# A decoder layer with retrieved experts on one core: 640 of 1032 tokens routed first, their gathered picks spread over the later stages of the other 392

## The chip, the core and the metric

One core of one Trainium2 chip runs the whole kernel. The metric is the device time of one execution in microseconds (us). The core has TensorE (PE, matrix products), VectorE (DVE), ScalarE (ACT), GpSimd (POOL) and SyncE (SP, which here only issues transfers); 16 DMA engines move data between main memory and the on-chip memory, SBUF. PSUM is the small memory into which PE writes, in 8 banks.

## What is computed

The input is a prompt of 1024 tokens and 8 sample tokens, 1024 channels each, all in f32. A layer normalises the rows, runs two branches (retention and differential attention), merges them behind sigmoid gates, adds the result to the input, and then adds for each token a weighted sum over 128 retrieved experts out of 16384:

```
z = rms_norm(x, g_mix)
m = sigmoid(z @ w_ga) * (r_out @ w_br_ret) + sigmoid(z @ w_gb) * (a_out @ w_br_att)
h = x + m @ w_out
z2 = rms_norm(h, g_ffn)
# per token: 8 heads, two halves of a query against 128 sub-keys each, top 16 of the sums
ids, gate = route(z2 @ w_query, sub_keys)
act = gelu(einsum('thkd,td->thk', expert_u[ids], z2), approximate=False) * gate
y = rms_norm(h + einsum('thk,thkd->td', act, expert_v[ids]), g_final)
```

## The kernel before, in words

Tokens are cut into 8 prompt tiles of 128 rows (t = 0 to 7) and one tile of the 8 sample tokens. The kernel is a row of stages, each a block in which every engine has its own program written out by hand, with semaphores between them; between blocks all engines meet. The stages are: norm; retention over the 8 tiles; the projection of attention; attention (`attention_phase`, L657: 32 steps, one tile and head each, a chain from PE to DVE to ACT to DVE to PE); the sample tokens against their states and cached pages (`sample_phase`, L853); the merge (`merge_phase`, L1107: 8 blocks of output channels by 3 blocks of 344 tokens, 28 matmuls each); the residual and second norm (`residual_phase`, L1183: tile by tile); routing (`routing_phase`, L1325: head by head over all 9 tiles, DVE finds the top 16); the gates (`gate_phase`, L1644); the experts (`expert_phase`, L1854) and the last norm.

The experts are done in two ways at once. Of the **dense** tokens, the last 512 prompt tokens, PE computes all 16384 experts, in 128 chunks `n` of 128 experts: `hidden` (L1959, U of the chunk times z2), a gelu on ACT, the product with the gate matrix of the chunk (`weigh`, L2006) and `values` (L1972, four chunks at a time), which DVE adds into `accT` (L2012, L2015). The gate matrix is made in `gate_phase`: per step of 8 tokens DVE compares an iota with the indices of the picks (two one-hot tensors, L1700; of every fourth step ACT makes the second), POOL multiplies one by the gates (L1689), PE multiplies the two (L1723), ACT copies the product to a staging buffer (L1744), and SP stores 8 MB per tile to `gate_scratch`. Of the **look-up** tokens, the first 512 prompt tokens and the 8 sample tokens, only the picked experts are computed. A pick `k` of a tile is one gather (`Lookup.gather`, L1799, issued by POOL: 128 rows of U and V together, 8 KB each), a dot on DVE (`dot`, L1807), a gelu on ACT for two picks at once (`weigh`, L1815), and an add on DVE (`add`, L1838). Two picks are a batch; the dots of a batch go ahead of the adds of the batch before. 4 tiles by 128 picks and 8 picks of the sample tokens make 520 picks, in 9 slots, all in the expert stage, after each `weigh(n)`:

```
for n in range(NK):
    weigh(n)
    ...
    look.on_dve(...)
```

Of the kernel before, what the change touches and what calls it, by code (L numbers as in the profile page):

```python
# [13 lines left out]
ds = bass.ds  # L14
# [8 lines left out]
TB = T // 3  # L23
BLOCKS = [(b * TB, (b + 1) * TB) for b in range(3)]
# [17 lines left out]
LT = NT // 2  # L42
DT = NT - LT
LOOK, DENSE = LT * P, DT * P
NKS = P // NS

# [14 lines left out]
class Scope(ExitStack):  # L61
# [21 lines left out]
    def block(self):  # L83
        for s in self.sems:
            self.nc.gpsimd.sem_inc(s, ONE)
        self.nc.all_engine_barrier()
        self.callback(self.zero)
        return self.enter_context(self.nc.Block())


def build(nc, a, stop=99):
    top = ExitStack()
    with top:
        def sb(name, shape, dt=F32, ctx=top):
            return ctx.enter_context(nc.sbuf_tensor(name, shape, dt))

        def sem(name, ctx=top):
            return ctx.enter_context(nc.semaphore(name))

        h_dram = nc.dram_tensor("h_scratch", [T, D], F32, kind="Internal").ap()  # L100
        g_dram = nc.dram_tensor("gate_scratch", [NK, P, DENSE], F32, kind="Internal").ap()
# [4 lines left out]
        ident = sb("ident", [P, P])  # L106
        lam = sb("lam", [P, 1])

        left = ExitStack()
        zT = sb("zT", [P, KD, T], ctx=left)  # L110
        with ExitStack() as mid:
            rT = sb("rT", [P, KD, T], ctx=mid)
            aT = sb("aT", [P, AH, T], ctx=mid)
            with ExitStack() as branches:

                s_rqk = sb("s_rqk", [NS, 2 * RH * RDK], ctx=branches)
                s_rv = sb("s_rv", [NS, RH * RDV], ctx=branches)
                s_aqk = sb("s_aqk", [NS, 2 * AH * 2 * ADQ], ctx=branches)
                s_av = sb("s_av", [NS, AH * ADV], ctx=branches)
                with Scope(nc) as ret:  # L120

                    w_ret = sb("w_ret", [P, KD, WR], ctx=ret)
                    w_ret_in = [ret.queue_sem(f"w_ret_loaded{b}") for b in range(WR // BANK)]
                    ret.callback(ret.zero)
                    norm_phase(nc, a, ps, ident, zT, lam, w_ret, w_ret_in)
                    retention_phase(nc, a, ps, ident, zT, rT, s_rqk, s_rv, w_ret, w_ret_in)
                with ExitStack() as att:
                    QT = sb("QT", [P, AH, SEQ], ctx=att)
                    KT = sb("KT", [P, AH, SEQ], ctx=att)
                    VA = sb("VA", [P, NT, AH * ADV], ctx=att)  # L130
                    if stop >= 3:
                        attention_projection(nc, a, ps, ident, zT, QT, KT, VA, s_aqk, s_av)
                    if stop >= 4:
                        attention_phase(nc, a, ps, ident, QT, KT, VA, aT, lam)
                if stop >= 5:
                    sample_phase(nc, a, ps, ident, s_rqk, s_rv, s_aqk, s_av, rT, aT, lam)
            if stop >= 6:
                mT = sb("mT", [P, KD, T], ctx=mid)
                w_out = sb("w_out", [P, KD, D], ctx=mid)
                merge_phase(nc, a, ps, zT, rT, aT, mT, w_out)  # L140
                residual_phase(nc, a, ps, ident, mT, w_out, h_dram, zT)
        z2T = zT
        if stop >= 7:
            def keep_right(name, shape, dt=F32):
                return top.enter_context(nc.sbuf_tensor(name, shape, dt, side="right"))

            ids = keep_right("expert_ids", [P, LT, PICKS], U32)
            ids_s = keep_right("expert_ids_sample", [P, PH], U32)
            gates = keep_right("pick_gates", [P, NT + 1, PH, TOPK])
            gates_s = keep_right("pick_gates_sample", [P, PH])  # L150
            with ExitStack() as route:
                gT = sb("gT", [P, DENSE], ctx=route)
                iT = sb("iT", [P, DENSE], ctx=route)
                jT = sb("jT", [P, DENSE], ctx=route)
                routing_phase(nc, a, ps, ident, z2T, gT, iT, jT, gates, ids, gates_s, ids_s, gs_dram, is_dram)
                gate_phase(nc, a, ps, gT, iT, jT, g_dram)
            expert_phase(nc, a, ps, ident, z2T, g_dram, gates, ids, gates_s, ids_s, h_dram, top, left)


def norm_rows(nc, name, ctx, ps, ident, zT, src, gain_cols, const_ready, consts, extra, after):  # L160

    def sb(n, shape):
        return ctx.enter_context(nc.sbuf_tensor(f"{name}_{n}", shape, F32))

    def sem(n):
        return ctx.sem(f"{name}_{n}")

    x = sb("x", [P, 2, D])
# [2045 lines left out]
```

## Time and profile before

| | |
|---|---|
| runs | 3: median 4112.89 us (4111.35 to 4115.78) |
| the profiled execution | 4099.47 us, span 4097.8 us, mean granted clock 0.924 |
| busy over the span | PE 3600.6 us (88%), DVE 2494.7 (61%), POOL 1142.8 (28%), ACT 565.0 (14%) |
| moved | 844.08 MB, mean 206 GB/s |
| gathers' queue | 553.68 MB in 77440 packets |

The profile is of one execution. Stages follow each other without overlap, so a table of the span by stages tells what each costs, and a busy share only means something inside its stage. A busy time of PE is that of the matrix products as modelled; an f32 product appears as two matmuls.

### The profile page before, as it was taken

Reading aid. Unit: us, or ns where it says so; the run is one execution under the profiler, and the core shown is the slowest. Engines: PE = TensorE matmul, PEld = TensorE weight load, DVE = VectorE, ACT = ScalarE, POOL = GpSimd, SP = SyncE. Lnnn points to the kernel's source line nnn. Section 1 sums busy time; section 2 is a strip of 40 time slices with the busy share of each in tenths; the row PEclk is TensorE's granted clock in tenths of the full one; section 3 lists DMA queues with packets and bytes.
Section 4 is the critical chain, followed back from the end, with each engine's and each line's share of the span. In section 5 each row is a group of like instructions: output and inputs, shape, how many; then the busy total and the mean of one; then the engine's idle time right before and its main releaser. Section 6 shows DMA issues by size and latency. Waiting matters only on the chain. (4 is left out here: it accounts for less than half of the span.)

```text
span 4097.8 us, 33029 instructions
## 1 busy us (share of the span) xinstructions
PE 3600.6 (88%) x10499; PEld 1869.7 (46%) x10499; DVE 2494.7 (61%) x5014; ACT 565.0 (14%) x1109; POOL 1142.8 (28%) x746
## 2 busy tenths in 40 slices
PE   5998989977999989880664799999999999999994
PEld 3553435533666536550663344444444444444442
DVE  2221116620000126998993788888888888888886
ACT  2110113300000011110773000000000000000001
POOL 0000000001000001333773444444444444444441
PEclk9999995877999999995887899999999999999997
DMA  4001000054010011000255999999999999999994
GB/s 136 0 0 68 26 16 1 1 165 159 36 36 36 31 62 41 26 15 0 82 162 193 417 396 401 395 395 400 398 400 400 398 397 396 401 394 399 400 385 176
DMA packets 250099, 844.08 MB, mean 206 GB/s; under 512 B 23098, under 2 KB 114122, under 8 KB 182146
## 3 DMA queue, kind: packets, MB, share of 16 engines
q0 software_dynamic: 77440, 553.68, 33.8%
q1 hardware_dynamic: 163154, 276.41, 19.1%
q10 hardware_dynamic: 9392, 12.62, 0.9%
q8 instruction: 54, 0.88, 0.1%
q14 instruction: 59, 0.48, 0.0%
HBM read 791.68 MB, written 50.96 MB: 206 GB/s over the span
## 5 line engine op out<-in xcount | busy, mean ns | idle before, releaser
L1799 POOL DMA_INDIRECT lk_rows<-in_expert_uv,expert_ids x512 | 795.3, 1553 | 982.1 <-DVE sums_and_z_rows L1838 864.5
L1959 PE MATMUL ps<-z_dense,ex_u 128*128 128x512 f32 x2048 | 890.8, 596 | 26.0 <-DVE ex_a L2006 15.1
L1972 PE MATMUL ps<-ex_a,ex_v 128*128 128x512 f32 x2048 | 894.9, 595 | 12.5 <-DVE accT L2015 6.3
L1838 DVE SCALAR_TENSOR_TENSOR sums_and_z_rows<-lk_rows,lk_weights,sums_and_z_rows 128x1024 f32<-128x1024 f32 x515 | 661.8, 1285 | 38.9
L1959 PEld LDWEIGHTS ps<-z_dense,ex_u 128*128 128x128 f32 x2048 | 391.3, 191 | 520.0 <-issue 508.1
L1972 PEld LDWEIGHTS ps<-ex_a,ex_v 128*128 128x128 f32 x2048 | 387.5, 190 | 514.8 <-issue 469.5
L1807 DVE SCALAR_TENSOR_TENSOR lk_rows<-lk_rows,sums_and_z_rows 128x1024 f32<-128x1024 f32 x520 | 614.8, 1218 | 11.3 <-DMA lk_rows<-in_expert_uv,expert_ids 11.2
L1176 DVE TENSOR_TENSOR mg_products<-mg_gates,ps 128x688 f32<-128x688 f32 x24 | 20.9, 871 | 367.8 <-ACT mg_gates L1166 367.8
L1453 PE MATMUL ps<-zT,rt_wq 128*128 128x344 f32 x768 | 234.0, 468 | 9.0 <-DMA rt_wq<-in_w_query 9.0
L2006 DVE TENSOR_TENSOR ex_a<-ps,ex_gates 128x512 f32<-128x512 f32 x128 | 88.6, 692 | 247.7 <-ACT ps L1987 244.9
L1154 PE MATMUL ps<-zT,mg_w 128*128 128x344 f32 x768 | 228.0, 455 | 11.8 <-DMA mg_w<-in_w_merge 11.8
L1723 PE MATMUL ps<-ga_onehot_i,ga_onehot_j 128*128 128x128 f32 x1024 | 159.0, 323 | 87.9 <-DVE ga_onehot_j L1700 87.3
L363 PE MATMUL ps<-w_ret,ret_z_tile 128*128 128x512 f32 x512 | 226.5, 599 | 9.5 <-POOL ret_z_tile L349 9.5
L1815 ACT ACTIVATE lk_weights<-lk_weights 128x2 f32<-128x2 f32 x260 | 53.2, 205 | 1217.9 <-DVE lk_rows L1807 1217.9
L1723 PEld LDWEIGHTS ps<-ga_onehot_i,ga_onehot_j 128*128 128x128 f32 x1024 | 148.4, 232 | 98.7 <-issue 58.8
L1453 PEld LDWEIGHTS ps<-zT,rt_wq 128*128 128x128 f32 x768 | 150.3, 197 | 90.2 <-issue 9.9
L1689 POOL TENSOR_TENSOR ga_onehot_i<-ga_onehot_i,gT 128x1024 f32<-128x1024 f32 x64 | 171.7, 2692 | 65.2 <-DVE ga_onehot_i L1700 65.2
L1154 PEld LDWEIGHTS ps<-zT,mg_w 128*128 128x128 f32 x768 | 146.9, 191 | 88.7 <-issue 13.3
L571 PE MATMUL ps<-ap_w,ap_z_tile 128*128 128x512 f32 x384 | 168.6, 599 | 16.9 <-DMA ap_w<-in_w_att 13.5
L2015 DVE TENSOR_TENSOR accT<-accT,ps 128x512 f32<-128x512 f32 x248 | 168.7, 680 | 19.2 <-PE ps L1972 19.2
L1700 DVE TENSOR_TENSOR ga_onehot_i<-ga_iota,iT 128x1024 f32<-128x1024 f32 x64 | 156.3, 2461 | 9.4 <-POOL ga_iota L1685 9.4
L363 PEld LDWEIGHTS ps<-w_ret,ret_z_tile 128*128 128x128 f32 x512 | 97.2, 192 | 124.0 <-issue 123.0
(288 smaller groups left out, 3091.6 us busy)
## 6 DMA issues: line engine op xcount, KB each, us to landing
ex_u<-in_expert_uT SPq DMA_DIRECT2D x128, 512.0 KB, 9.0
ex_v<-in_expert_v SPq DMA_DIRECT2D x128, 512.0 KB, 11.0
gate_scratch<-ga_stage SPq DMA_DIRECT2D x4, 8192.0 KB, 30.4
ex_gates<-gate_scratch SPq DMA_DIRECT2D x128, 256.0 KB, 11.6
mg_w<-in_w_merge SPq DMA_DIRECT2D x8, 1792.0 KB, 7.2
w_ret<-in_w_ret SPq DMA_DIRECT2D x4, 2048.0 KB, 18.2
sa_key_pages<-in_cache_kT SPq DMA_DIRECT2D x32, 256.0 KB, 3.2
sa_value_pages<-in_cache_v POOLq DMA_DIRECT2D x32, 256.0 KB, 3.2
```

The lines of the kernel that those rows point to most:

```text
L363: last = nc.tensor.matmul(ps[0:rows, b, :], lhs(c), W[:, c, b * BANK:(b + 1) * BANK], start=(c == 0), stop=(c == KD - 1))
L571: last = nc.tensor.matmul(ps[0:rows, 3 * u + b, :], lhs(c), W[:, c, b * BANK:(b + 1) * BANK], start=(c == 0), stop=(c == KD - 1))
L1154: last = nc.tensor.matmul(ps[:, 4 * s + bank, 0:TB], w[:, u, n, :], x[:, c, lo:hi], start=(c == 0), stop=(c == cnt - 1))
L1453: last = nc.tensor.matmul(ps[:, 3 * c + b, 0:TB], wq[:, c, k, :], z2T[:, k, lo:hi], start=(k == 0), stop=(k == KD - 1))
L1689: nc.gpsimd.tensor_tensor(oi[:, s, :, :], oi[:, s, :, :], gT[:, ds(col, GT)].unsqueeze(2).to_broadcast([P, GT, NK]), ALU.mult).then_inc(we ...
L1723: last = nc.tensor.matmul(ps[:, 2 * s + k // 4, (k % 4) * NK:(k % 4 + 1) * NK], oj[:, SLOT[s], k, :], oi[:, s, k, :], start=True, stop=True)
L1799: pool.indirect_dma_start(out=self.slot[:, s, :], out_offset=None, in_=self.a["expert_uv"], in_offset=bass.IndirectOffsetOnAxis(ap=index, ...
L1807: self.nc.vector.scalar_tensor_tensor(out=u, in0=u, scalar=1.0, in1=self.rows[:, t + 1, :], op0=ALU.mult, op1=ALU.mult, accum_out=self.w[: ...
L1838: self.nc.vector.scalar_tensor_tensor(out=total, in0=v, scalar=w, in1=total, op0=ALU.mult, op1=ALU.add).then_inc(self.added, 1)
L1959: last = nc.tensor.matmul(ps[:, n % 2, :], U[:, n % UB, k, :], zD[:, k, :], start=(k == 0), stop=(k == KD - 1))
L1972: last = nc.tensor.matmul(ps[:, 2 + m % 2, :], V[:, s, m * P:(m + 1) * P], A[:, s, :], start=(c == 0), stop=(c == GC - 1))
L2015: nc.vector.tensor_tensor(accT[:, m, :], accT[:, m, :], ps[:, 2 + m % 2, :], ALU.add).then_inc(f_added, 1)
```

## The change

Five tiles (640 tokens) are looked up and three (384 tokens) are dense. The kernel is run in two halves: half A is tiles 0 to 4, half B tiles 5 to 7 and the 8 sample tokens (392 columns). Norm, retention and the projection are done for all tokens as before. Then come attention, merge, residual and routing of A; then attention, sample tokens, merge, residual and routing of B, the gates and the experts. The picks of A run beside the stages of B: `on_pool`, `on_dve` and `on_act` of `Lookup` stand in the programs of the engines there. There are 5 by 128 and 8 = 648 picks, 324 batches: 12 in attention B (1 a step), 20 in the sample stage (2 for each sample token and 4 behind), 56 in merge B (7 a step, 8 steps), 8 in residual B, none in routing B, 24 in the gates (8 after each tile) and 204 in the experts. Slots go from 9 to 8.

With it go smaller edits. The gain `g_ffn` is applied to rows, and the rows of z2 go to memory and come back as the other operand of the dots (`open_tile`); the adds start from the rows of h and their sums are stored (`store_tile`). The stage that turned z2 into rows, between gates and experts, is gone, as is the copying of a tile's columns by POOL ahead of matmuls. The gates of the picks are applied by ACT (one gelu and two copies a batch) and no longer by DVE. The merge weights, `w_query`, the sub-keys and `w_out` are loaded once for each half; `w_out` is loaded at the start of the residual stage, no longer during the merge. The state of the sample tokens comes in two alternating buffers of 0.5 MB. In the gates DVE makes both one-hot tensors of every step, from an iota that lies in PSUM; there are 3 sets of them and one staging buffer, so a tile's first copy waits for the store of the tile before. Loops are written out, and SBUF is placed at fixed addresses.

```diff
-LT = NT // 2
+LT = 5
...
-    SLOTS = 9
+    SLOTS = 8
...
+        attention_phase(nc, a, ps, ident, mem, A, ATT_A, KT, VA, lam, None)
+        merge_phase(nc, a, ps, mem, A, MERGE_A, None)
+        residual_phase(nc, a, ps, ident, mem, A, RES_A, h_dram, z_dram, None)
+        routing_phase(nc, a, ps, ident, mem, A, ROUTE_A, look, None, gs_dram, is_dram)
+
+        attention_phase(nc, a, ps, ident, mem, B, ATT_B, KT, VA, lam, look)
+        sample_phase(nc, a, ps, ident, mem, B, s_rqk, s_rv, s_aqk, s_av, lam, look)
+        merge_phase(nc, a, ps, mem, B, MERGE_B, look)
+        residual_phase(nc, a, ps, ident, mem, B, RES_B, h_dram, z_dram, look)
...
+        gate_phase(nc, a, ps, mem, picks, g_dram, look)
...
+        expert_phase(nc, a, ps, mem, B, g_dram, accT, look)
```

The new functions, as they stand in the changed kernel:

```
    def on_dve(self, dve, count=1):
        for b in range(self.dve_at, min(self.dve_at + count, self.batches)):
            for n in self.of(b):
                self.dot(dve, n)
            if b:
                self.adds(dve, b - 1)
            self.dve_at = b + 1

    def on_pool(self, pool, count):
        end = self.BATCH * (self.dve_at_of_pool() + count - 1) + self.SLOTS
        for n in range(self.gathered, min(end, len(self.steps))):
            self.gather(pool, n)
            self.gathered = n + 1
...
    def dot(self, dve, n):
        ...
        dve.wait_ge(self.landed[s], 16 * (n // self.SLOTS + 1))
        ...
    def add(self, dve, n):
        ...
        dve.wait_ge(self.weighed, ONE + n // self.BATCH + 1)
        ...
    def gather(self, pool, n):
        ...
        if n >= self.SLOTS:
            pool.wait_ge(self.added, ONE + n - self.SLOTS + 1)
        ...
            # merge_phase on DVE
            for n, (k, b) in enumerate(steps):
                s, (lo, hi) = n % 2, half.blocks[b]
                if look:
                    look.on_dve(dve, PER)
                dve.wait_ge(gated, ONE + n + 1)
...
            # gate_phase on DVE
            for n in steps:
                s, col = n % SETS, n * GT
                if n >= SETS:
                    dve.wait_ge(done, ONE + n - SETS + 1)
                onehots(oi[:, s, :, :], iT, col, hot_i)
                onehots(oj[:, s, :, :], jT, col, hot_j)
                if n % PER == PER - 1:
                    look.on_dve(dve, BETWEEN)
...
            # gate_phase on ACT
                if tile and local == 0:
                    act.wait_ge(out, ONE + 16 * tile)
                nc.scalar.activation(stage[:, :, local:local + GT].rearrange("p i t -> p t i"),
                                     ps[:, 2 * s:2 * s + 2, :].rearrange("p b (t i) -> p (b t) i", i=NK),
                                     ACT.Copy).then_inc(kept, 1)
```

How it moves instructions is seen at two places. The first is DVE in the merge: `mg_products` and `mT` are the gated products and their sum, `lk_` are the picks. Before:

```order
L1176 TENSOR_TENSOR mg_products<-mg_gates,ps 128x688
L1179 ISA
L1179 TENSOR_TENSOR mT<-mg_products 128x344
L1176 TENSOR_TENSOR mg_products<-mg_gates,ps 128x688
L1179 ISA
```

Merge B of the changed kernel:

```order
L208 SCALAR_TENSOR_TENSOR lk_rows,lk_weights<-lk_rows,lk_z_rows 128x1024 x2
L239 SCALAR_TENSOR_TENSOR lk_sums<-lk_rows,lk_weights,lk_sums 128x1024 x2
L1331 TENSOR_TENSOR mgB_products<-mgB_gates,ps 128x784
L1334 TENSOR_TENSOR mT_B<-mgB_products 128x392
L208 SCALAR_TENSOR_TENSOR lk_rows,lk_weights<-lk_rows,lk_z_rows 128x1024 x2
L239 SCALAR_TENSOR_TENSOR lk_sums<-lk_rows,lk_weights,lk_sums 128x1024 x2
```

Between two steps of the merge stand seven such pairs, two dots and two adds each; two of them are shown.

The second is the gates, on DVE around the end of a tile (`ga_onehot_i` and `ga_onehot_j` are the one-hot tensors). Before, one tile follows the other:

```order
L1700 TENSOR_TENSOR ga_onehot_i<-ga_iota,iT 128x1024
L1700 ISA
L1700 TENSOR_TENSOR ga_onehot_j<-ga_iota,jT 128x1024
L1700 ISA
L1700 TENSOR_TENSOR ga_onehot_i<-ga_iota,iT 128x1024
```

In the changed kernel the first operand lies in PSUM, and behind the last pair of a tile come the picks of 8 batches:

```order
L1849 TENSOR_TENSOR ga_onehot_j<-ps,jT 128x1024
L1849 TENSOR_TENSOR ga_onehot_i<-ps,iT 128x1024
L1849 TENSOR_TENSOR ga_onehot_j<-ps,jT 128x1024
L208 SCALAR_TENSOR_TENSOR lk_rows,lk_weights<-lk_rows,lk_z_rows 128x1024 x2
L239 SCALAR_TENSOR_TENSOR lk_sums<-lk_rows,lk_weights,lk_sums 128x1024 x2
```

The one-hot tensors of the next tile now stand behind 16 dots and 16 adds.

## Rows read from the trace of the kernel before

**Rows 1.** Busy time by stretch: us, PE, PEld, DVE, ACT, POOL, clock, DMA, GB/s.

```profile
596.00:719.00 123.00, 111.68 (x267) 61.17 (x268) 71.29 (x198) 38.79 (x107) 0.00 (x0) 0.51 0.01 1
719.00:812.00 93.00, 86.26 (x358) 52.65 (x356) 62.45 (x111) 37.74 (x63) 0.00 (x0) 0.85 0.00 1
812.00:829.00 17.00, 5.10 (x32) 4.86 (x32) 12.09 (x20) 1.66 (x3) 0.00 (x0) 0.78 0.00 1
829.00:985.00 156.00, 112.40 (x347) 46.44 (x347) 25.54 (x70) 4.26 (x8) 22.57 (x35) 0.76 0.53 162
985.00:1389.00 404.00, 390.79 (x1344) 256.35 (x1344) 33.31 (x48) 23.01 (x28) 0.56 (x1) 0.98 0.12 47
1389.00:1533.00 144.00, 134.46 (x360) 59.71 (x360) 29.89 (x45) 22.45 (x35) 8.34 (x12) 0.96 0.18 59
1533.00:1558.00 25.00, 20.31 (x70) 13.20 (x71) 0.25 (x3) 2.55 (x5) 0.24 (x2) 0.83 0.30 106
1558.00:1907.00 349.00, 255.62 (x988) 172.04 (x986) 327.36 (x1901) 37.40 (x76) 109.26 (x94) 0.87 0.07 20
1907.00:1939.00 32.00, 3.08 (x12) 2.29 (x12) 23.83 (x10) 2.96 (x4) 10.43 (x3) 0.50 0.01 1
1939.00:2224.00 285.00, 165.06 (x1064) 154.23 (x1064) 237.93 (x120) 175.76 (x213) 173.24 (x67) 0.79 0.42 118
2224.00:4060.00 1836.00, 1775.72 (x4096) 778.80 (x4096) 1521.87 (x2204) 128.68 (x389) 808.27 (x520) 0.98 0.98 389
```

**Rows 2.** The same view, two stretches inside the expert stage.

```profile
2232.00:2332.00 100.00, 75.78 (x160) 32.56 (x159) 71.27 (x104) 7.14 (x22) 41.96 (x28) 0.87 1.02 417
2432.00:3432.00 1000.00, 996.26 (x2311) 437.19 (x2309) 847.27 (x1227) 71.43 (x216) 450.27 (x289) 1.00 1.00 398
```

**Rows 3.** Page, costliest groups: busy us, mean ns, idle before, releaser.

```profile
L1959 PE MATMUL ps<-z_dense,ex_u 128*128 128x512 f32 x2048 | 890.8, 596 | 26.0 <-DVE ex_a L2006 15.1
L1972 PE MATMUL ps<-ex_a,ex_v 128*128 128x512 f32 x2048 | 894.9, 595 | 12.5 <-DVE accT L2015 6.3
L1807 DVE SCALAR_TENSOR_TENSOR lk_rows<-lk_rows,sums_and_z_rows 128x1024 f32<-128x1024 f32 x520 | 614.8, 1218 | 11.3 <-DMA lk_rows<-in_expert_uv,expert_ids 11.2
L1838 DVE SCALAR_TENSOR_TENSOR sums_and_z_rows<-lk_rows,lk_weights,sums_and_z_rows 128x1024 f32<-128x1024 f32 x515 | 661.8, 1285 | 38.9
L2006 DVE TENSOR_TENSOR ex_a<-ps,ex_gates 128x512 f32<-128x512 f32 x128 | 88.6, 692 | 247.7 <-ACT ps L1987 244.9
L2015 DVE TENSOR_TENSOR accT<-accT,ps 128x512 f32<-128x512 f32 x248 | 168.7, 680 | 19.2 <-PE ps L1972 19.2
```

**Rows 4.** DMA issues in the stretch 2432 to 3432: count, KB, us to landing.

```profile
ex_gates<-gate_scratch SPq DMA_DIRECT2D x72, 256.0 KB, 11.5
lk_rows<-in_expert_uv,expert_ids POOLq DMA_INDIRECT x289, 10.2
```

**Rows 5.** Groups by line, merge stage, DVE.

```profile
L1176 DVE TENSOR_TENSOR mg_products<-mg_gates,ps 128x688 f32<-128x688 f32 x24 | 20.9, 871 | 367.8 <-ACT mg_gates L1166 367.8
L1179 DVE TENSOR_TENSOR mT<-mg_products 128x344 f32 x24 | 12.4, 517 | 3.6 <-DVE mg_products L1176 1.3
```

**Rows 6.** Page, DMA issues: count, KB each, us to landing.

```profile
gate_scratch<-ga_stage SPq DMA_DIRECT2D x4, 8192.0 KB, 30.4
mg_w<-in_w_merge SPq DMA_DIRECT2D x8, 1792.0 KB, 7.2
```

**Rows 7.** Timeline of the gates, DVE and POOL: start us, us.

```profile
2004.49 2.91 DVE L1700 TENSOR_TENSOR ga_onehot_i<-ga_iota,iT 128x1024 f32<-128x1024 f32 x1
...
2007.33 1.21 DVE L1700 TENSOR_TENSOR ga_onehot_j<-ga_iota,jT 128x1024 f32<-128x1024 f32 x1
...
2007.65 2.64 POOL L1689 TENSOR_TENSOR ga_onehot_i<-ga_onehot_i,gT 128x1024 f32<-128x1024 f32 x1 [1.33 <-DVE ga_onehot_i L1700]
```

**Rows 8.** Line L1284: count, ns (min/median/max), first and last start.

```profile
L1284 DVE TENSOR_TENSOR rs_h<-rs_x,ps x9: 1209/1221/1222, 1406.3 to 1522.3; 128x1024 f32<-128x1024 f32 x8, 8x1024 f32<-8x1024 f32 x1
```

More of the change, by code:

```diff
@@ L478, in _ @@
             tile_rotate(0)
-            with dve.Fori(0, NT - 1) as t:
+            for t in range(NT - 1):
                 chunk(t)
@@ L509, in _ @@
             keep_v(0, P, v[:, :])
-            with act.Fori(0, NT - 1) as t:
+            for t in range(NT - 1):
                 chunk(t)
@@ L563, in _, with project @@
         def _(pe):
-            def project(t, u, rows, lhs, first=False):
-                if not first:
+            def project(t, rows=P):
+                u, z = t % 2, halves[t].columns(halves[t].z, t, rows)
+                if t >= 2:
                     pe.wait_ge(rotated, ONE + t - 1)
@@ L683, in attention_phase @@
         SC = float(ADQ) ** -0.5
-        steps = [(t, h) for t in range(NT) for h in range(AH)]
+        steps = [(first + m, h) for m in range(M) for h in range(AH)]
         N = len(steps)
@@ L994, in _ @@
             pe.wait_ge(r_norm, ONE + 1)
[L995 to L996 removed]
+            for part in range(2):
+                last = nc.tensor.transpose(ps[:, 7, part * J:(part + 1) * J], rn[:, part * P:(part + 1) * P],
                                            ident[0:J, 0:J])
@@ L1257, in _, with product @@
+                if look:
+                    look.on_act(act, 2)
+            keep(*tiles[-1])
+            for u in range(2):
+                act.wait_ge(out[u], ONE + 16 * sum(v == u for i, v, it, t, lo, rows in tiles))
         @block.tensor
         def _(pe):
-            def product(it, u, rows):
-                pe.wait_ge(m_in[u], ONE + it + 1)
-                pe.wait_ge(added[u], ONE + it)
+            def product(i, u, it, t, lo, rows):
+                m = half.columns(half.m, t, rows)
+                if it:
+                    pe.wait_ge(added[u], ONE + it)
@@ L1275, in _ @@
-            with_previous(product, turn)(pe)
+                                               z[0:rows, u, c * P:(c + 1) * P], ident[0:rows, 0:rows])
+                last.then_inc(turned[u], 1)
+            product(*tiles[0])
+            for tile, following in zip(tiles, tiles[1:]):
+                product(*following)
+                turn(*tile)
+            turn(*tiles[-1])
         @block.vector
         def _(dve):
-            def add(it, u, rows):
+            dve.wait_ge(s_gain, ONE + 16)
@@ L1476, in _ @@
             scores(0, 1)
-            with pe.Fori(1, PH) as h:
+            for h in range(1, PH):
                 queries(h, 0)
@@ L1613, in _ @@
             head(0, True)
-            with dve.Fori(1, PH) as h:
+            for h in range(1, PH):
                 head(h, False)
```

1569 lines of the change are left out of this document (756 added, 813 removed).

## Prediction

> **What bounds the kernel now.** I read the stages first, then the inside of the largest, then the prices of single operations. In the table by stretch [rows 1] each stage has another limit. In attention (596 to 829) no engine is full: DVE works 71 of 123 us and 62 of 93, and PE has a clock of 0.51 in the first part. The merge (985 to 1389) is PE's, 390.79 of 404 us, and so is the residual stage, 134.46 of 144. Routing's heads (1558 to 1907) are DVE's, 327.36 of 349. In the gates (1939 to 2224) DVE works 238 of 285 us and POOL 173. The experts take 1836 us, with PE busy 1775.72 and the DMA share at 0.98.
>
> Which of the two bounds the experts is read from two stretches [rows 2]. Over 1000 us in the middle PE is busy 996 us at a clock of 1.00 and DMA moves 398 GB/s. 72 chunks pass in it [rows 4], 13.89 us each; the matmuls alone are (890.8 + 894.9) / 128 = 13.95 us a chunk [rows 3]. So PE sets the pace, and 398 is what is asked for: two loads of 0.524 MB, a gate chunk of 0.262 and 289 / 72 = 4.01 gathers of 1.049 MB are 5.52 MB in 13.89 us. In the first 100 us PE is busy only 75.78 us while DMA moves 417 GB/s: there DMA is the limit. It stands only 5% behind PE. That margin is what the change spends.
>
> **Prices.** A pick costs DVE a dot of 1.218 us and an add of 1.285 [rows 3], 2.50 us, and DMA 1.049 MB, at 417 GB/s 2.51 us [rows 2]. Work on f32 columns scales with their number: 384/512 for dense work, 640/1032 and 392/1032 for the halves.
>
> **Edits with one answer.** Norm to projection stay at 596 us: only copies by POOL go there. ACT's two added copies a batch lie on an engine that is busy 129 of 1836 us [rows 1]. The stage of z2 rows goes; it was part of the 285 us of the gates' stretch. Rows of z2 and h that are loaded and sums that are stored, 15 transfers of 0.524 MB, are 19 us of DMA at 417 GB/s [rows 2], spread over all of half B; I charge nothing, and where DMA is full (merge B, experts) they cost up to that. The loads of cached values go from POOL's queue to SP's, behind loads of states that wait for a buffer; that lies in the bounds of the sample stage.
>
> **Half A.** Its first five attention tiles take 123 us, and the end of the stage 17 [rows 1]: 140. Merge A is PE's: 404 x 640/1032 = 251, and 265 if the idle 13 us do not shrink; I take 262. Residual A is 144 / 9 = 16 us a tile, 80, and the 4 MB of `w_out` are now awaited. 1.75 MB of merge weights land in 7.2 us [rows 6], so they take some 17, of which the first half must be there: 88 to 97, I take 95. Routing A scales with tiles, (25 + 349 + 32) x 5/9 = 226, or, if its start and end of 57 us are fixed, 57 + 194 = 251. The end is DVE work over all tiles, the start a load and a first product: 245. A ends at 596 + 742 = 1338.
>
> **Half B, where the picks stand.** They are in DVE's program, so what DVE is waited for there waits for them too.
> - Attention B: 93 + 17 = 110 us if its 24 picks (60 us) hide, 170 if none does. DVE is twice in the chain of each step, and the picks stand between two steps; 12 steps of 7.75 become some 11.5: 155.
> - Sample tokens: DMA moved 162 GB/s for 156 us, 25 MB, and gets 42 MB more: 161 us at 417 GB/s. With all 100 us of picks in series it is 256. The picks sit in the loop over the tokens, whose loads they compete with, and few in the end of the stage: 205.
> - Merge B: PE needs 391 x 392/1032 = 148 us. 112 picks are 280 us of DVE, its own products 33.3 x 392/1032 = 13 [rows 5]: 293. DMA has 117.4 MB of gathers and 14.7 of weights, 317 us at 417 GB/s, 332 at 398. I take 317; PE is half idle.
> - Residual B: 4 tiles of 16 us and 14 for `w_out`, 78, or 118 with 16 picks in series. The picks stand behind a tile's second norm while PE has the next tile, but the load meets the gathers: 103.
> - Routing B has no picks: 180 to 57 + 155 = 212, as in A: 208.
> - Gates: what bounds a step before is seen in the timeline [rows 7]. A one-hot of DVE takes 2.91 us beside POOL's product and 1.21 without, and POOL's takes 2.64. DVE operations with one operand in PSUM last 1.209 to 1.222 us [rows 8]; none was seen stretched. So a step is POOL's 2.7 us, 48 are 130. If DVE is still held, it is 2.91 + 1.21 = 4.12, 198. The 48 picks (120 us) stand in series: the one-hots of the next tile are behind them. A store of 8 MB takes 30.4 us [rows 6], and 16 gathers ask DMA for 40 us meanwhile. I estimate that the store ends some 20 us behind the picks. Three sets give the next tile 8 us of that, so two tiles lose some 15 each; the last store costs 25. With 10 at the start: 315. Between 265 (stores hidden) and 383 (DVE held).
> - Experts: PE needs 13.95 x 0.75 = 10.46 us a chunk. DVE has 408 / 128 = 3.19 picks, 8.0 us, and (0.692 + 2 x 0.680) x 0.75 = 1.5 [rows 3]: 9.5. DMA has 1.049 + 0.197 + 3.19 x 1.049 = 4.59 MB, at 417 GB/s 11.0 us. So DMA takes the lead over PE: 128 x 11.0 = 1408. Outside the chunks there were 1836 - 128 x 13.89 = 58 us; the slots are filled already and the z2 rows are gone, so 40: 1448. At 398 GB/s it is 11.53 and 1516, at PE's pace 1379.
>
> The last norm stays at 38. **Sum:** 1338 + 155 + 205 + 317 + 103 + 208 + 315 + 1448 + 38 = 4127, against a span of 4097.8: +29. The experts give 388 us back, and the stages ahead cost 417 more, since 240 picks that hid beside PE are now mostly paid. The profiled execution took 4099.47, and the runs' median is 13 above it, so I forecast 4112.89 + 29 = 4142.
>
> On DMA a rule speaks against the change. The Trainium skill, "DMA: Bandwidth & Descriptors", Specifications, gives main memory's limit for one core as some 358 GB/s and the ceiling on the SBUF side as 435. By 358 a chunk would take 12.8 us and merge B 369, some 4430 in all. The trace disagrees: 398 GB/s were held for 1000 us [rows 2]. By 435 a chunk would take 10.55.
>
> **Rivals.**
> 1. *DVE's idle time takes the picks* (faster). In attention, with the sample tokens and in the residual stage of B I charge 45 + 44 + 25 us above the lower bounds, and 50 for stores in the gates. If all these 164 us hide, the time is 3978; with half of them, as I would take it, 4060. It decides from 37 us on. For it: DVE works only 25.54 of 156 us with the sample tokens and 29.89 of 144 in the residual stage [rows 1]. Against: DVE works in order, and a pick holds back what stands behind it.
> 2. *DMA carries more than 417 GB/s* (faster). Then experts run at PE's 10.46 and merge B at DVE's 293: 4142 - 69 - 24 = 4049. It decides from some 426 GB/s on, where both give 37 us. For it: 417 was measured with much waiting on one load [rows 2]; against: no stretch of the rows shows more.
> 3. *DVE is still held by POOL, or DMA stays at 398* (slower by more). The first adds 68 us in the gates, the second 68 in the experts and 15 in the merge: 4210 to 4293; one and a part of the other 4225. For the first: three of the four operands are where they were. For the second: 398 was held far longer than 417 [rows 2]. Against both: the row of an operand in PSUM [rows 8], and that PE, not DMA, set the 398.
> 4. *PE's clock falls in the experts.* Where PE waited for DMA, the mean clock was 0.87, part of the time at 1.2 instead of 2.4 GHz; where it did not, 1.00 [rows 2]. PE would now wait 0.5 us in 11. At 0.87 a chunk takes 12.0 us: +131, 4273. Against: the waits are short. The Trainium skill, "TensorE: Matmul & The Clock Gate", Part 1, has the low clock as the state after idle and the high one as what activity earns; that agrees with both stretches, and it does not say which one this chunk will be like.
> 5. *Main memory holds DMA at some 358 GB/s*: 4430, as above.
>
> **How the numbers follow.** Forecast 0.47, rival 1 0.22, rival 2 0.08, rival 3 0.15, rival 4 0.06, rival 5 0.02. A measurement of this kernel can tell some 0.2% from no change, 8 us. The forecast's own range is 4085 to 4210, from the bounds of routing, merge and one of the four stages; of its 0.47 I put 0.03 below 4105, 0.05 within 8 us of 4113 and 0.39 above. So faster is 0.22 + 0.08 + 0.03 = 0.33, same 0.05, slower 0.39 + 0.15 + 0.06 + 0.02 = 0.62. The range 4040 to 4275 takes in the middle of rivals 1 and 2 and most of 3 and 4.
>
> **What would show it.** A begins B at 1338: attention B from there. In merge B PE is busy about half, DVE over 90%, DMA near 417 GB/s. In the gates one-hots of 1.2 us, and idle DVE at the start of a tile that waits for PE, behind ACT, behind the store. In the experts a chunk of 11.0 us, PE some 95% busy with waits for `ex_u`, `ex_v` or DVE, and DMA at 417. It is wrong if the experts take under 1400 us (rival 2) or over 1500 (3, 4), or if the stages of B from attention to gates take under 1200 us together instead of 1303 (rival 1).

## The result, and the profile after

The changed kernel takes 4206.96 us (4 runs, 4201.97 to 4212.0), against 4112.12 (4 runs) for the kernel before: ratio 1.024, 95% interval 1.0206 to 1.0273. It is slower, as forecast, but by 95 us and not by 29, so the forecast of the sign held and that of the size didn't. The profiled execution of the changed kernel took 4203.96 us with a span of 4202.1.

The busy time by stretch, as in [rows 1], of the changed kernel: us, PE, PEld, DVE, ACT, POOL, clock, DMA share, GB/s. From above: attention A, merge A, residual A, routing A, attention B, sample tokens, merge B, residual B, routing B, gates, experts.

```profile
586.00:715.00 129.00, 113.93 (x294) 65.21 (x295) 75.06 (x200) 40.42 (x108) 0.00 (x0) 0.51 0.01 1
715.00:975.00 260.00, 244.62 (x900) 172.28 (x898) 22.80 (x35) 12.55 (x17) 0.00 (x0) 0.97 0.15 57
975.00:1070.00 95.00, 75.67 (x200) 35.81 (x200) 14.12 (x20) 12.71 (x21) 0.00 (x0) 0.90 0.36 133
1070.00:1310.00 240.00, 163.90 (x672) 119.78 (x672) 202.99 (x1141) 25.52 (x50) 75.41 (x100) 0.84 0.13 40
1310.00:1455.00 145.00, 117.41 (x360) 70.97 (x360) 122.40 (x191) 74.24 (x122) 40.91 (x32) 0.64 0.60 225
1455.00:1712.00 257.00, 120.57 (x348) 47.81 (x347) 121.49 (x192) 23.04 (x72) 72.13 (x43) 0.69 0.73 262
1712.00:2032.00 320.00, 163.65 (x448) 91.83 (x448) 281.23 (x352) 65.37 (x192) 196.65 (x115) 0.75 1.01 415
2032.00:2142.00 110.00, 60.69 (x160) 25.19 (x160) 49.15 (x64) 23.97 (x48) 27.16 (x16) 0.78 0.63 235
2142.00:2335.00 193.00, 116.87 (x393) 69.34 (x393) 165.56 (x950) 20.67 (x53) 63.86 (x100) 0.77 0.16 50
2335.00:2655.00 320.00, 104.59 (x768) 99.13 (x768) 227.86 (x241) 109.90 (x121) 166.41 (x97) 0.67 0.65 236
2655.00:4165.00 1510.00, 1378.35 (x4096) 797.01 (x4096) 1162.23 (x1610) 187.50 (x740) 650.54 (x420) 0.96 0.97 389
```

Beside the forecast, in us:

| | forecast | after | off |
|---|---|---|---|
| start of attention B | 1338 | 1310 | -28 |
| attention B | 155 | 145 | -10 |
| sample tokens | 205 | 257 | +52 |
| merge B | 317 | 320 | +3 |
| residual B | 103 | 110 | +7 |
| routing B | 208 | 193 | -15 |
| gates | 315 | 320 | +5 |
| experts | 1448 | 1510 | +62 |
| last norm | 38 | 37 | -1 |

The sum of the last column is 75, and 4127 + 75 = 4202. Two terms carry the miss: the sample tokens and the experts, 114 us together. The other seven come to 39 us below the forecast and hide a third of it.

**The experts.** DMA is the fullest resource, as forecast, but it does not run at 417 GB/s. First 1000 us from the middle in the same view, which answer to [rows 2]; then DMA in that stretch (queue of the gathers with its share of 16 engines; issues with count, KB, us to landing), which answer to [rows 4].

```profile
2955.00:3955.00 1000.00, 928.47 (x2785) 538.46 (x2784) 791.16 (x1097) 127.54 (x504) 442.08 (x283) 0.97 0.99 401
```

```profile
q0 software_dynamic: 40558, 292.23, 71.7%
ex_u<-in_expert_uT SPq DMA_DIRECT2D x87, 512.0 KB, 14.3
ex_gates<-gate_scratch SPq DMA_DIRECT2D x87, 192.0 KB, 8.2
lk_rows<-in_expert_uv,lk_ids POOLq DMA_INDIRECT x277, 12.0
```

87 chunks in 1000 us are 11.49 us each, and DMA moves 401 GB/s. PE is busy 928 us of 1000 and waits for most of the rest. The waits of that stretch, in us in total, times, and the longest:

```profile
POOL lk_rows L198 <- DVE lk_sums L239: 523.6, 140, 17.4
DVE accT L2011 <- PE ps L1976: 176.8, 43, 12.2
PE ps L1963 <- DMA ex_u<-in_expert_uT: 61.2, 21, 4.9
DVE lk_rows L208 <- DMA lk_rows<-in_expert_uv,lk_ids: 16.6, 12, 3.8
```

PE waits 61 us for `ex_u`; DVE 177 us for PE's `values`, and 17 us for rows; POOL, 524 us for DVE's adds, which free slots. Against [rows 3], the page of the changed kernel has PE's main wait at DMA now, and DVE waits a little more for rows; the store of a gate tile has gone from 30.4 us to 68.0 ([rows 6] has the former), and a chunk of U from 9.0 us to 14.3. The first line below is of the page before, the others are of the changed kernel's:

```profile
ex_u<-in_expert_uT SPq DMA_DIRECT2D x128, 512.0 KB, 9.0
L1963 PE MATMUL ps<-zT_B,ex_u 128*128 128x384 f32 x2048 | 716.0, 511 | 171.5 <-DMA ex_u<-in_expert_uT 171.5
L208 DVE SCALAR_TENSOR_TENSOR lk_rows<-lk_rows,lk_z_rows 128x1024 f32<-128x1024 f32 x648 | 772.6, 1223 | 62.3 <-DMA lk_rows<-in_expert_uv,lk_ids 57.6
gate_scratch<-ga_stage SPq DMA_DIRECT2D x3, 8192.0 KB, 68.0
```

**The sample tokens.** DMA's share there is 0.73, so it isn't full. The waits of DVE and PE in 1455 to 1712:

```profile
DVE sa_k_masked L1185 <- DMA sa_state<-in_state: 44.0, 4, 11.5
DVE sa_q_padded L1246 <- PE ps L1169: 40.5, 1, 40.5
DVE sa_state L1207 <- DMA sa_state<-in_state: 19.5, 2, 10.2
PE ps L1136 <- DMA sa_key_pages<-in_cache_kT: 89.6, 7, 27.8
```

DVE waits 63 us for states, PE 90 us for keys. What they stand in is seen in the timeline of one token (start us, us; SPq is SP's queue):

```profile
1524.75 0.39 SPq L1048 DMA_DIRECT2D sa_state<-in_state  x1
1525.91 6.28 SPq L1057 DMA_DIRECT2D sa_key_pages<-in_cache_kT  x4
1534.43 0.47 DVE L1185 TENSOR_SCALAR sa_k_masked<-s_rqk,ident 8x512 f32<-8x512 f32 x1 [11.49 <-DMA sa_state<-in_state]
1537.81 5.62 PE L1136 MATMUL ps<-sa_key_pages,sa_att_q_padded 128*64 128x512 f32 x8 [11.17 <-DMA sa_key_pages<-in_cache_kT]
1543.36 1.91 PE L1119 MATMUL ps<-sa_state,sa_q_padded 128*32 128x256 f32 x8
1545.30 0.38 SPq L1048 DMA_DIRECT2D sa_state<-in_state  x1
```

SP issues a state when the read of two tokens earlier (L1119) has freed its buffer, the keys behind it. The state lands 9.7 us later, the keys 11.9. PE multiplies the keys (5.6 us), then reads the state of the token before (1.9), and only then the next state is issued: 1524.75 to 1545.30, 20.6 us for a token. It is a ring of latencies in which DMA is idle for part of the time and picks come in between.

**The gates** came within 5 us of the forecast, and both things that it named are seen: the one-hots aren't stretched, and each of the first two stores costs ACT 32 us (count and ns min/median/max first, then waits):

```profile
L1849 DVE TENSOR_TENSOR ga_onehot_i<-ps,iT x48: 1211/1215/1225, 2340.9 to 2578.7; 128x1024 f32<-128x1024 f32 x48
L1836 POOL TENSOR_TENSOR ga_onehot_i<-ga_onehot_i,gT x48: 1887/1897/1902, 2342.2 to 2580.0; 128x1024 f32<-128x1024 f32 x48
```

```profile
ACT ga_stage L1882 <- DMA gate_scratch<-ga_stage: 64.4, 2, 32.5
DVE ga_onehot_i L1849 <- PE ps L1871: 44.8, 5, 21.2
```

That the sum is so near is partly luck. POOL's product took 1.90 us and not 2.64, so that the 48 steps took 109 us where 130 were forecast. The rest took more: 129 us for the picks (forecast 120), 45 of idle DVE behind the first two stores (30), 30 behind the last one (25).

### The profile page after: what moved, and what is told of

Read it like the earlier page. It is cut to its first block and busy times, and to the rows that moved or that the text cites. A ratio compares the mean times of both kernels' runs of the same rounds, so it can differ in the third digit from the quotient of the medians.

```text
span 4202.1 us, 32255 instructions
## 1 busy us (share of the span) xinstructions
PE 3194.1 (76%) x10192; PEld 1860.9 (44%) x10192; DVE 2589.5 (62%) x5283; ACT 670.5 (16%) x1711; POOL 1294.6 (31%) x930
## 5 line engine op out<-in xcount | busy, mean ns | idle before, releaser
L198 POOL DMA_INDIRECT lk_rows<-in_expert_uv,lk_ids x640 | 1031.6, 1612 | 1369.3 <-DVE lk_sums L239 1269.6
L239 DVE SCALAR_TENSOR_TENSOR lk_sums<-lk_rows,lk_weights,lk_sums 128x1024 f32<-128x1024 f32 x647 | 829.8, 1283 | 38.6 <-DVE lk_sums L239 1.4
L1963 PE MATMUL ps<-zT_B,ex_u 128*128 128x384 f32 x2048 | 716.0, 511 | 171.5 <-DMA ex_u<-in_expert_uT 171.5
L208 DVE SCALAR_TENSOR_TENSOR lk_rows<-lk_rows,lk_z_rows 128x1024 f32<-128x1024 f32 x648 | 772.6, 1223 | 62.3 <-DMA lk_rows<-in_expert_uv,lk_ids 57.6
L1976 PE MATMUL ps<-ex_a,ex_v 128*128 128x384 f32 x2048 | 672.4, 489 | 27.5 <-DVE accT L2011 16.5
L1963 PEld LDWEIGHTS ps<-zT_B,ex_u 128*128 128x128 f32 x2048 | 407.3, 200 | 474.8 <-DMA ex_u<-in_expert_uT 191.4
L221 ACT ACTIVATE lk_weights<-lk_weights,lk_gates 128x1 f32<-128x1 f32 x640 | 153.5, 286 | 10.5
L1307 PE MATMUL ps<-zT_A,mgA_w 128*128 128x320 f32 x512 | 143.0, 439 | 12.1 <-DMA mgA_w<-in_w_merge 12.1
L1606 PE MATMUL ps<-zT_A,rtA_wq 128*128 128x320 f32 x512 | 143.3, 442 | 10.1 <-DMA rtA_wq<-in_w_query 10.1
L497 PE MATMUL ps<-w_ret,zT_A 128*128 128x512 f32 x320 | 141.1, 598 | 9.2 <-POOL ret_state L484 9.2
## 6 DMA issues: line engine op xcount, KB each, us to landing
ex_u<-in_expert_uT SPq DMA_DIRECT2D x128, 512.0 KB, 14.3
```

Of the source, the lines that this page charges most:

```text
L198: pool.indirect_dma_start(out=self.slot[:, s, :], out_offset=None, in_=self.a["expert_uv"], in_offset=bass.IndirectOffsetOnAxis(ap=index, ...
L208: self.nc.vector.scalar_tensor_tensor(out=u, in0=u, scalar=1.0, in1=self.z[:, t % 2, :], op0=ALU.mult, op1=ALU.mult, accum_out=self.w[:, t ...
L221: last = self.nc.scalar.activation(self.w[:, t % 2, c:c + 1], self.w[:, t % 2, c:c + 1], ACT.Copy, scale=gate[:, c:c + 1])
L239: self.nc.vector.scalar_tensor_tensor(out=total, in0=v, scalar=w, in1=total, op0=ALU.mult, op1=ALU.add).then_inc(self.added, 1)
L497: last = nc.tensor.matmul(ps[0:rows, b, :], z[:, c, :], W[:, c, b * BANK:(b + 1) * BANK], start=(c == 0), stop=(c == KD - 1))
L1307: last = nc.tensor.matmul(ps[:, 4 * s + bank, 0:hi - lo], w[:, k % 2, i, :], x[:, c, lo:hi], start=(c == 0), stop=(c == cnt - 1))
```

## Experiments

The reference of each is a set of runs of the kernel before on the same chip. Their median was 4112 us beside the changed kernel and 4094 to 4100 beside the experiments, so a ratio can't be set against the first row's more finely than some 0.4%. Spans and stretches are from one profiled execution of each run. Stretches are measured here from the first transfer or instruction of a stage to that of the next (sample tokens: page table to merge weights; gates: iota to first U; experts: first U to the load of the last norm's gain), so they differ by a few us from the table above. In the kernel before, the sample stage measured so takes 154.8 us (829.8 to 984.6). Where two runs have the same program for a stage, its length still differs: the experts took 1501.8 to 1514.2 us in five of them, the sample stage 243.4 and 253.0 in e11 and e8. A difference of some 10 us in one stage shows nothing by itself.

| run | sample | gates | experts | span | ratio to before |
|---|---|---|---|---|---|
| changed kernel | 250.7 | 316.3 | 1512.0 | 4202.1 | 1.024 (1.0206 to 1.0273) |
| e1_keys_first | 225.8 | 317.7 | 1509.5 | 4175.5 | 1.0219 (1.0169 to 1.027) |
| e2_sample_no_picks | 187.9 | 316.4 | 1565.3 | 4194.9 | 1.0241 (1.0176 to 1.0306) |
| e3_u_buffers_8 | 250.4 | 316.7 | 1456.9 | 4149.4 | 1.0133 (1.0083 to 1.0183) |
| e4_iota_in_sbuf | 253.3 | 374.6 | 1508.0 | 4263.9 | 1.0413 (1.0347 to 1.0479) |
| e5_gates_spread | 252.9 | 314.4 | 1514.2 | 4205.5 | 1.029 (1.0261 to 1.0319) |
| e7_three_states | 221.5 | 316.3 | 1501.8 | 4163.3 | 1.0196 (1.0167 to 1.0225) |
| e6_all_three | 214.6 | 316.2 | 1468.4 | 4131.6 | 1.009 (1.0069 to 1.0112) |
| e9_three_states_no_picks | 140.0 | 316.7 | 1565.4 | 4141.6 | one run |
| e10_u8_no_sample_picks | 188.0 | 316.7 | 1557.0 | 4188.7 | one run |
| e8_best | 253.0 | 320.7 | 1391.9 | 4113.2 | 1.0028 (1.0011 to 1.0044) |
| e11_residual_two | 243.4 | 318.6 | 1420.3 | 4103.7 | 1.0053 (1.0031 to 1.0075) |
| e12_loop_one | 215.6 | 317.0 | 1456.2 | 4111.4 | 1.0037 (1.0016 to 1.0058) |

### What holds the sample tokens

**e1_keys_first**

```diff
             for b in range(NS):
-                states(b)
                 keys(b)
+                states(b)
```

> One edit in the sample stage: SP issues the key pages of a token ahead of its state, no longer behind it. In the changed kernel this stage took 257 us where I had 205, and per token 22 to 23 us pass. Theory R, a ring: the state of token b waits on SP for its buffer (two buffers, free after the read of b-2 and its store), the keys of b stand behind that wait, land 11 to 12 us later, and PE reads the state of b-1 only after the keys of b. Then taking the keys out of the ring gives 12 to 17 us a token: the stage comes to 190 to 215 us, the whole to some 4155. Theory D, DMA and the 40 gathers alone set the stage: no order of issue helps, under 10 us change, 4197 to 4207.

The stage fell by 25 us, to 226. That is less than theory R said and more than theory D allowed: the keys stood in the ring, but they weren't all of it. The whole moved by 27 us in span; the interval of the ratio overlaps that of the changed kernel, so the stage's own length carries the verdict.

**e2_sample_no_picks**

```diff
-            look.on_pool(pool, 2 * NS + TAIL)
...
-                look.on_act(act, 2)
...
-                look.on_dve(dve, 2)
...
```

> The 20 batches (40 picks) of the sample stage go to the experts instead. If the picks cost the sample stage all of the 101 us by which it is longer than before (156 us), it returns to 150 to 165 us; if the two state buffers cost by themselves, it stays above 180. In the experts 40 picks are 41.9 MB: where DMA is the bound there at some 400 GB/s they cost 105 us, so the experts take 1610 to 1620 and the whole stays within 20 us of 4207; were the experts held by something else than DMA, they would cost less, under 1580.

The stage took 188 us, above 180 and 33 over the 155 of the kernel before: that is what the loads' buffers and order cost by themselves, and 63 us went with the picks. In the experts the 40 picks cost 53 us, 1.3 us each, half of what a full DMA would take. So the experts were *not* simply full of DMA: there were gaps that more gathers filled. The middle of that stage, in the view by stretch, shows it: with more to move, the rate is higher than in the changed kernel. In that stretch DVE waits for rows, which come by DMA, and hardly for PE's `values`, the other way round from the changed kernel (17 and 177 us).

```profile
2950.00:3950.00 1000.00, 899.89 (x2657) 519.98 (x2656) 821.19 (x1123) 129.77 (x517) 421.23 (x298) 0.95 1.02 413
```

```profile
DVE lk_rows L208 <- DMA lk_rows<-in_expert_uv,lk_ids: 147.9, 115, 4.5
DVE accT L2004 <- PE ps L1969: 13.7, 15, 1.6
```

**e7_three_states**

```diff
-        state = sb("state", [P, 2, RH, RDV])
+        SB = 3
+        state = sb("state", [P, SB, RH, RDV])
...
-                states(b)
                 keys(b)
+                states(b)
...
+            for b in range(NS):
+                values(b)
```

> The sample stage with keys ahead of states, three state buffers and the values loaded last; the picks stay. Keys first alone gave 226 us of 251 (first transfer to first transfer of the merge). Theory R, the ring through the states' buffers: a third buffer takes most of the rest of DVE's 47 us of waits for states, 195 to 210. If what is left is picks in series on DVE and DMA, it stays at 218 to 226.

The stage took 221.5 us, 4 less than with the keys first alone, which is within the difference between runs: with the picks in place the states' buffers are not what is left.

**e9_three_states_no_picks** is e7 with the picks of that stage taken out as in e2.

> The sample stage with three state buffers and keys first, as in the run with the picks (221 us), but its 20 batches go to the experts. It separates what the loads' order and buffers cost from what the picks cost. With the two state buffers as changed and no picks the stage took 188 us, before the change 156. If buffers and order were those 32 us, the stage now comes to 155 to 165, and the 40 picks cost 56 to 66 us in it, 1.4 to 1.65 each. If the picks are all that matters, it stays at 180 to 190.

140 us, in one run, even under the 155 of the kernel before. So buffers and order are 188 - 140 = 48 us where no picks stand between, and the picks are 221.5 - 140 = 81.5 us, 2.0 each. The two overlap: together they are 111 us above 140 (250.7), not 48 + 81.5 = 130. So the stage's growth over the kernel before, 96 us (154.8 to 250.7), can be split in more than one way: with the picks gone 33 us are left and 63 go (1.6 us a pick); with the ring loosened first, 29 go in e7 and the picks then cost 81.5. Both parts are shown, their shares are not. DVE's longest single wait is not for a state but for PE behind the values at the end, in e9 as in the changed kernel, 49.3 and 40.5 us:

```profile
DVE sa_q_padded L1238 <- PE ps L1164: 49.3, 1, 49.3
```

### What holds the experts

**e3_u_buffers_8**

```diff
-    UB, GB = 3, 3
+    UB, GB = 8, 3
...
+            AHEAD = UB - 1
...
-                if n + 2 < NK:
-                    load_u(n + 2)
+                if n + AHEAD < NK:
+                    load_u(n + AHEAD)
```

> In the experts U gets 8 buffers and is loaded 7 chunks ahead, no longer 3 and 2; nothing else changes. The chunk took 11.49 us at 401 GB/s where I had 11.0 at 417. Theory C, coupling: DMA runs dry for moments, since PE waits for a late chunk of U, DVE behind PE, the slots behind DVE and the gathers behind the slots; then early U keeps all going, the chunk comes to 11.0 to 11.1 us and the whole to some 4150. Theory L, a limit: 401 GB/s is what this mix of transfers gets, the chunk stays at 11.4 to 11.5 and the whole within 10 us of 4207.

The experts fell by 55 us to 1457, (1457 - 40) / 128 = 11.07 us a chunk with the forecast's 40 us outside (11.50 in the changed kernel by the same sum): theory C. In 1000 us of the middle 89 chunks of U are issued where there were 87, 11.24 us each, so a part of the gain lies nearer the ends. This stretch, and two waits of it:

```profile
2960.00:3960.00 1000.00, 937.61 (x2834) 545.22 (x2833) 811.39 (x1119) 130.34 (x515) 425.72 (x290) 0.97 1.02 412
```

```profile
DVE lk_rows L208 <- DMA lk_rows<-in_expert_uv,lk_ids: 129.6, 97, 4.3
DVE accT L2013 <- PE ps L1978: 42.2, 18, 4.7
```

DMA moves 412 GB/s now, with a share of 1.02 where it was 0.99. PE's wait for `ex_u`, 61 us, is gone from the list. DVE waits 130 us for rows where it waited 17, and 42 for PE's `values` where it waited 177. The wait has gone to the one place where DMA itself is last. POOL waits as long as before for slots (531 us, 524 in the changed kernel), so its wait alone doesn't tell the two cases apart; DVE's does.

**e10_u8_no_sample_picks** has 8 buffers, and the picks as in e2.

> U in 8 buffers, and the 40 picks of the sample stage in the experts. With 3 buffers these 40 picks, 41.9 MB, cost the experts only 53 us (1512 to 1565). Theory C, coupling: DMA had idle moments that they filled; with 8 buffers it has none, so they cost 41.9 MB / 414 GB/s = 101 us, and the experts come to 1550 to 1565, hardly under the 1565 with 3 buffers. If the 8 buffers had only shortened a start or an end, the picks would again cost about 53 and the experts come to 1505 to 1515.

1557 us: the 40 picks cost 100 us (1457 to 1557), where they cost 53 with 3 buffers. With the gaps gone a pick costs DMA's 2.51 us in full. That both come to the same length, 1565 and 1557, says that the 3 buffers lose little (8 us, in one run) when a chunk has 3.5 picks, as here, and not 3.19.

### The gates

**e4_iota_in_sbuf**

```diff
-        io = ps[:, 6, 0:NK]
+        io = sb("iota", [P, NK])[:, :]
```

> One part of the change undone: the iota of the gates lies in SBUF again, no longer in PSUM. In the changed kernel a one-hot takes 1.21 us, POOL's product 1.90 and a step 2.26. If the operand in PSUM is what keeps DVE and POOL apart, one-hots again take up to 2.9 us, a step 4.0 to 4.1, and the stage gets 48 x 1.8 = 85 us longer: some 4290. If the two were held apart before by something else (the order of their waits, four sets), nothing changes: 4200 to 4212.

The stage grew by 58 us, the whole to 1.041 of before. The operations of this run, against those of the changed kernel above:

```profile
L1849 DVE TENSOR_TENSOR ga_onehot_i<-ga_iota,iT x48: 1217/2912/2917, 2349.4 to 2643.1; 128x1024 f32<-128x1024 f32 x48
L1836 POOL TENSOR_TENSOR ga_onehot_i<-ga_onehot_i,gT x48: 2064/2810/2870, 2350.8 to 2646.1; 128x1024 f32<-128x1024 f32 x48
```

One of the two one-hots of a step takes 2.91 us again, and POOL's product 2.81 in place of 1.90. The place of one operand decides, as the forecast took it. Its price was 58 us and not 85: the one-hots of all steps took 72 us more, since the first ones of a tile, with no product beside them, stay at 1.2 us, and DVE's idle time behind the stores fell by 16 (44.8 to 28.3).

**e5_gates_spread**

```diff
-        BETWEEN = 8
+        BETWEEN = 3
+        INSIDE = (7, 9, 11, 13, 14)
...
+                if n >= PER and n % PER == 3:
+                    pool.wait_ge(out, ONE + 16 * (n // PER))
+                    look.on_pool(pool, BETWEEN)
...
+                if n % PER in INSIDE:
+                    look.on_dve(dve, 1)
```

> The gates alone are reordered: behind a tile only 3 batches whose rows have landed, no gather until the tile's store is through, and the other 5 batches inside the next tile's steps. In the changed kernel a store lands 68 us after its issue, beside 16 gathers, ACT waits 32 us for it twice and the stage ends 25 us on the last one; in a tile's steps DMA moves only 29 to 34 GB/s. If DMA's time on the store and the gathers, 30 + 40 us between two tiles, is what costs, the stage goes from 317 us to 260 to 275 and the experts stay within 10 us of 1510: the ratio to before falls from 1.024 to about 1.012. If the picks' time on DVE is what costs, the stage stays above 305.

Nothing came of it: 314 us in place of 316, and the ratio no better. ACT waits 49 us for stores in place of 64, but picks among the steps meet POOL's product. Two rows of the timeline, POOL then DVE, and the adds of the whole stage by line:

```profile
2386.16 2.06 POOL L1837 TENSOR_TENSOR ga_onehot_i<-ga_onehot_i,gT 128x1024 f32<-128x1024 f32 x1
2386.39 4.31 DVE L239 SCALAR_TENSOR_TENSOR lk_sums<-lk_rows,lk_weights,lk_sums 128x1024 f32<-128x1024 f32 x2
```

```profile
L239 DVE SCALAR_TENSOR_TENSOR lk_sums<-lk_rows,lk_weights,lk_sums 128x1024 f32<-128x1024 f32 x48 | 76.4, 1592 | 2.8
```

Two adds take 4.31 us beside a product, 2.68 elsewhere; the 48 adds of the stage take 76.4 us where they took 61.6. Unlike the one-hots, they have both operands in SBUF. So ACT's waits for the stores fell by 15 us and the adds took 15 more; DVE still stood idle 39 us behind PE and the store, 45 in the changed kernel.

### Putting it together

**e6_all_three** joins e3, e7 and e5.

> The three edits together: U in 8 buffers (experts 1512 to 1457 us), the sample stage with keys first and three states, the gates reordered. If the gains add up, 55 + 25 to 50 + 45 to 55 us, the span falls from 4202 to 4040 to 4075, 1 to 1.5% under the kernel before. If they take from each other, since a stage that ends sooner only hands its transfers on to a DMA that is full in the experts, it stays above 4090.

Span 4131.6, ratio 1.009. The gains of e3 and e7 add (44 of 55 us in the experts, 36 in the sample stage); e5 adds nothing. That it stays above 4090 is mostly the 45 to 55 us that had been asked of e5; the experts gave 11 us less than in e3 alone, about what runs differ by.

**e8_best** joins e3 and e7 with the gates as in the changed kernel, and `TAIL` 12 instead of 4 and 3 batches a tile in residual B.

> The two edits that paid, U in 8 buffers and the sample stage with keys first and three states, and picks put where DVE waits: 12 batches instead of 4 at the end of the sample stage, where DVE waits 48 us for the values, and 3 instead of 2 after each tile of residual B. 20 batches leave the experts. If DVE's wait takes them, the sample stage grows by 10 to 25 us and the residual by 5 to 10, while the experts lose 40 picks x 2.53 = 100: the span comes to 4060 to 4085, at or just under the kernel before. If they only move, since the gathers delay the values, the sample stage grows by over 60 and the span stays above 4110.

Span 4113.2, ratio 1.0028. The expectation counts wrongly: 8 batches more at the end of the sample stage and one more for each of four tiles are 12 batches, 24 picks, not 20 and 40, so by its own price the experts should lose 61 us. They lost 65 (1456.9 in e3 to 1391.9), 2.7 us a pick, with 384 picks left in them. The sample stage grew by 31.5 us for 16 picks (221.5 in e7 to 253.0), residual B by 21 for 8 (first load to first load of routing, 96.7 to 117.6). So the wait did not take them: what left the experts came back ahead of them. In the middle of the experts PE and DMA are both nearly full now:

```profile
2950.00:3950.00 1000.00, 968.87 (x2975) 561.88 (x2973) 806.92 (x1115) 129.81 (x510) 406.02 (x285) 1.00 1.02 413
```

**e11_residual_two** takes the third batch of residual B back, **e12_loop_one** has besides 1 batch for each token in the sample loop.

> As the version with 12 batches at the end of the sample stage, but with 2 batches after a tile of residual B again. The third cost that stage 21 us (97 to 118) for 8 picks, 2.6 each, as much as DMA takes for a pick. The residual falls back to 97, the experts get 8 picks, 8 to 20 us by PE's or by DMA's price: 4095 to 4112, no change to that version within 0.4%.

> As the version before it, with 1 batch instead of 2 for each sample token: 16 picks go from the loop to the experts. In the loop picks cost some 2.0 us each beside the ring of loads. If the ring has room for a pick or two, the stage falls by 30 to 40 us (253 to about 218) and the experts gain 16 x 2.53 = 40 at most, 25 if PE already shares the bound: the span comes to 4085 to 4105. If the picks in the loop were hidden anyway, the stage falls by under 10 and the span rises to over 4120.

1.0053 and 1.0037: neither differs clearly from e8. In e11 the residual fell by 21 us and the experts grew by 28 for 8 picks; in e12 the sample stage fell by 28 us against e11 and the experts grew by 36 for 16. So the picks in the loop were not hidden (e12's second theory), but what the stage gave the experts took. In all, with U in 8 buffers a pick cost 1.7 to 2.0 us in the sample stage, 2.6 in residual B and 2.2 to 3.6 in the experts; with stages that differ by some 10 us from run to run these prices can't be told apart, and moving a pick gained nothing that shows. No version here beats the kernel before.

## Why the prediction was right or wrong

**Right: what bounds, and the sign.** DMA took the lead over PE in the experts, PE was busy only half of merge B (164 of 320 us) with DMA at 415 GB/s, and every stage but the sample tokens and the experts came within 15 us. The balance, "the experts give 388 us back, and the stages ahead cost 417 more", was right in its form: it came out as 326 back (1836 - 1510) against 431 more (2655 where the experts start, 2224 before).

**Wrong: the term of the experts**, "at 417 GB/s 11.0 us. So DMA takes the lead over PE: 128 x 11.0 = 1408". The step that failed is the rate, a chunk at 11.0 us that took 11.49: 417 was read from a stretch in which DMA was full, and put into a stage in which other engines stop it. In the changed kernel U came only 2 chunks ahead through a DMA that was busy with gathers (it landed after 14.3 us, before after 9.0). A late U held PE, PE held DVE (`total` waits for `values`), DVE held the slots, and the slots held the gathers: 401 GB/s and 11.49 us. e3 takes just that away and gives 11.07; e2 and e10 show the gaps from the other side, since 40 more picks cost 53 us with them and 100 without. PE's term of the chunk held: in e8, at a clock of 1.00, its 2975 matmuls, 32 to a chunk, are 968.87 / 2975 x 32 = 10.42 us a chunk where 10.46 were forecast. The forecast had both ends, 11.0 and 11.53 at 398, and chose the wrong one with rival 3's chance of 0.15 on the other. But rival 3's reason, DMA that stays at 398 by its mix, was not what happened: the same mix went at 412.

**Wrong: the term of the sample tokens**, "The picks sit in the loop over the tokens, whose loads they compete with, and few in the end of the stage: 205". The bounds were 161 and 256, and the stage took 257. The step that failed is that both bounds price the picks alone, by DMA's rate and by DVE's time beside the stage as it was, and put the new loads at nothing: the text named the move "behind loads of states that wait for a buffer" and left it within the bounds. The stage got a limit of its own by it, the ring of loads: 33 us over the kernel before without any pick (e2). Loosening it took 25 and 29 us off with the picks in place (e1, e7) and 48 without them (e9). And the 40 picks, charged 49 us (205 - 156), cost 63 beside the ring and 81.5 without it, 1.6 to 2.0 each and not 1.2.

**Half A** was 28 us too dear. The profile has attention starting 10 us sooner, where the stages ahead lost copies of columns that the forecast priced at nothing, and its five tiles and their end at 129 us in place of 140; why, no run here tells. Merge, residual and routing came to 260, 95 and 240 us (262, 95, 245). The bound of 265 for merge A counts the idle 13 us twice: 391 x 640/1032 + 13 is 256. Likewise 265 for the gates with all stores hidden should be 260, since 55 us were charged for them; neither moves the forecast.

**Rival 1**, idle time of DVE that takes the picks, did not come: from attention to gates the stages of B took 1345 us, not under 1200. The clearest against it is that a pick cost 1.6 to 2.0 us (e2, e9) in a stage where DVE was busy 25.54 of 156 us before [rows 1]. **Rival 2** falls: no stretch went clearly above 417. **Rival 3**'s first half falls by the one-hots' 1.21 us, and e4 shows what it would have cost. **Rival 4** hardly came: the clock in the experts was 0.96 over the stage and 0.97 in its middle, and e3, 55 us shorter, has the same 0.97 there. **Rival 5**, and with it the 358 GB/s of the Trainium skill, "DMA: Bandwidth & Descriptors", Specifications, is contradicted here, where one core runs the kernel, by 415 GB/s over merge B.

## What to carry to other kernels

When a change makes a second resource the bound, price the stage by that resource's full rate only if nothing can stop it from being asked: look at how far ahead the smaller transfers are issued, since a late one stops the engines that free the buffers of the larger. Bounds by rates don't contain a stage that is a ring of load, use, release and load; its length is to be added up from landing times under the new load. Work that was hidden beside the bound of one stage has its price again wherever it is moved: idle time of the engine that does it did not take it here, neither with the sample tokens nor in residual B.

## What the runs showed of the hardware

POOL's product and DVE's comparison held each other up when both DVE operands lay in SBUF, a DVE operation of 1.21 us beside the product taking 2.91 and POOL's product 2.81 instead of 1.90 (e4); with one operand in PSUM neither was stretched. An add of a pick is stretched in the same way: two took 4.31 us beside the product and 2.68 elsewhere (e5). That POOL's product also gets a third faster with it was not expected. The Trainium skill, "SBUF — State Buffer", Who interferes with whom, says that a DVE instruction with two SBUF inputs contends with a GpSimd instruction that reads SBUF, and one with at most one SBUF input (outside its two-port modes) doesn't; both runs agree with it.

What is not settled is how the sample stage's growth divides between the ring and the picks, since the two overlap, and why POOL's product took 2.64 us in the kernel before and 2.81 in e4; no run here separates either.
